# Expert tiles of 32 slots on four column groups of TensorE, with the down product one tile behind

### What is the reference?

```python
h = rms_norm(x, ffn_norm[i])                     # (1024, 1024)
gidx = top_k(softmax(h @ wg1 + bg1), 1)          # one of 4 groups
eidx = top_k(expert logits of that group, 2)     # two of its 8 experts
weight = softmax(ev) * gp
# every one of the 2048 assignments (token, expert):
y = (silu(xe @ w_gate[e]) * (xe @ w_up[e])) @ w_down[e]   # 1024 -> 512 -> 1024
x[token] += weight * y
```

### Which lines change?

A tile has 32 slots (`T = P // 4`), at least two per expert. Rows are gathered as quarters on 128 partitions, and each product runs as four matmuls on four groups of 32 columns; gate and up are one product into one bank. TensorE runs a tile as gate and up of tile g, transposes of the rows of g + 1, down product of tile g - 1, transpose of the hidden values of g. GpSimd gathers into two buffers, and VectorE copies a tile's rows into `x_now` before they are transposed. Results leave through two buffers. The lists of rows are products of one-hot matrices on TensorE. The table in HBM and its scatters are gone. `w_down` comes into its slot in pieces of one row of 1024 per partition, in place of two. The diff, cut:

```diff
-T = P // 2
+T = P // 4
+MOST = 126
...
+        x_rows = [view(E0 + QW * b, QW) for b in range(2)]
+        y_rows = [view(E0 + 512 + QW * b, QW) for b in range(2)]
+        x_now = view(E0 + 1928, QW)
+        xT = view(E0 + 1024, 2, P)
+        gated = view(E0 + 1280, P)
+        hidden = view(E0 + 1408, P)
+        hiddenT = view(E0 + 1536, P)
...
-                        sp.dma_start(wslot[b][2].rearrange("p (h c) n -> p h (c n)", h=2),
-                                     one.rearrange("a (h p c) n -> p (a h) (c n)", p=P, h=2)
+                        sp.dma_start(wslot[b][2], one.rearrange("a (c p) n -> p (a c) n", p=P)
                                      ).then_inc(w_in_sem[2][b], 16)
...
+                    for e in range(RING):
+                        for k in range(3):
+                            load_weights(e, e, k)
...
+                    downs = sp.to_reg(tiles_through + 1)
...
+                GATE_UP, LIST, TURN, HTURN, DOWN = 0, 2, 4, 5, 6
+                for c in range(2 * NT):
+                    if c % NT == 0:
+                        pe.wait_ge(one_hots, 2 * l + c // NT + 1)
+                    for q in range(4):
+                        last = nc.tensor.matmul(psum[T * q:T * (q + 1), BANK * LIST:BANK * LIST + NG],
+                                                at_row[:, c, :], at_tile[:, c, :],
+                                                start=c == 0, stop=c == 2 * NT - 1)
+                last.then_inc(listed, 1)
+                def turn_rows(count):
+                    pe.wait_ge(m.staged, count)
+                    turn(lambda k: x_now[:, P * k:P * (k + 1)], TURN, 2, m.turned)
                 turn_rows(1)
...
+                def gate_up(count, b):
+                    pe.wait_ge(m.xT_kept, count)
                     for k in range(KD):
...
+                        for q in range(4):
+                            last = nc.tensor.matmul(psum[T * q:T * (q + 1), BANK * GATE_UP:BANK * GATE_UP + 2 * QF],
+                                                    xT[:, k % 2, T * (k // 2):T * (k // 2 + 1)],
+                                                    pair_of[b][:, :, k, QF * q:QF * (q + 1)],
                                                     start=k == 0, stop=k == KD - 1)
...
+                    last.then_inc(m.gate_up, 1)
+                def down(count, b):
+                    pe.wait_ge(m.hid_kept, count)
+                    pe.wait_ge(m.y_kept, count)
+                    for c in range(KF):
+                        for q in range(4):
+                            last = nc.tensor.matmul(psum[T * q:T * (q + 1), BANK * DOWN:BANK * DOWN + QW],
+                                                    hiddenT[:, T * c:T * (c + 1)],
+                                                    wslot[b][2][:, c, QW * q:QW * (q + 1)],
+                                                    start=c == 0, stop=c == KF - 1)
+                    last.then_inc(m.down, 1)
+                def tile(g, b, down_slot, down_landed, landed=None):
+                    here, next_ = pe.to_reg(g + 1), pe.to_reg(g + 2)
+                    if landed:
+                        for k in range(2):
+                            pe.wait_ge(w_in_sem[k][b], landed)
+                    gate_up(here, b)
+                    turn_rows(next_)
+                    pe.wait_ge(w_in_sem[2][down_slot], down_landed)
+                    down(here, down_slot)
+                    pe.wait_ge(m.hidden, here)
+                    turn(lambda k: hidden, HTURN, 1, m.hid_turned)
+                def loads(b, turn_of_slot):
+                    return NE // RING * l + (l if b < NE % RING else 0) + turn_of_slot + 1
                 def expert(e, b, turn_of_slot):
...
+                    prev = (b - 1) % RING if not isinstance(e, int) or e > 0 else b
+                    landed = [loads(b, turn_of_slot), loads(prev, turn_of_slot - (prev > b))]
+                    tiles = pe.value_load(meta[0:1, ds(e, 1), 0:1], min_val=2, max_val=MAX_TILES)
+                    before = pe.value_load(meta[0:1, ds(e, 1), 1:2], min_val=0, max_val=MOST)
+                    own, of_prev = (pe.to_reg(16 * n) for n in landed)
+                    tile(before, b, prev, of_prev, own)
+                    with pe.Fori(1, tiles) as j:
+                        tile(before + j, b, b, own)
+                expert(0, 0, 0)
+                with pe.Fori(0, (NE - 2) // RING) as er:
+                    for j in range(RING):
+                        expert(er * RING + j + 1, (j + 1) % RING, er + (j + 1) // RING)
+                expert(NE - 1, (NE - 1) % RING, (NE - 1) // RING)
+                last = pe.value_load(total[0:1, 0:1], min_val=1, max_val=MOST)
+                b = (NE - 1) % RING
+                pe.wait_ge(w_in_sem[2][b], 16 * (NE // RING + 1) * (l + 1))
+                down(pe.to_reg(last + 1), b)
                 end_phase(pe, f"moe{l}")
             moe(0)
...
+                act.wait_ge(lists, once)
+                tiles = act.value_load(total[0:1, 0:1], min_val=1, max_val=MOST)
+                def keep_y(g):
+                    act.wait_ge(m.down, act.to_reg(g + 1))
+                    act.wait_ge(m.scattered[0], act.to_reg(((g + 1) >> 1) * 16 + 16))
+                    act.wait_ge(m.scattered[1], act.to_reg((g >> 1) * 16 + 16))
+                    at = ((g + 1) & 1) * QW + (E0 + 512)
+                    nc.scalar.activation(arena[:, ds(at, QW)], bank(6)[:, 0:QW], ACT.Copy).then_inc(m.y_kept, 1)
                 with act.Fori(0, tiles) as g:
...
+                    act.wait_ge(m.gate_up, g + 1)
+                    nc.scalar.activation(gated, bank(0)[:, 0:QF], ACT.Silu).then_inc(m.silu, 1)
+                    keep_y(g)
+                    act.wait_ge(m.hid_turned, g + 1)
+                    nc.scalar.activation(hiddenT, bank(5)[:, 0:P], ACT.Copy).then_inc(m.hid_kept, 1)
+                keep_y(tiles)
+                nc.scalar.activation(gated[:, 0:1], gated[:, 0:1], ACT.Copy).then_inc(m.y_kept, 1)
...
+                pos_k, base_k, tile_k, row_k, at_k = (t16[:, j, :] for j in range(5))
+                r(nc.vector.tensor_scalar(ntile, cnt, 1.0 / T, 31.0 / 64, ALU.mult, ALU.add))
+                r(nc.vector.tensor_scalar(ntile, ntile, ROUND, None, ALU.add))
+                r(nc.vector.tensor_scalar(ntile, ntile, -ROUND, 2.0, ALU.add, ALU.max))
+                r(nc.vector.tensor_tensor_scan(out=upto, data0=ones[:, 0:NE], data1=ntile, initial=0.0,
                                                op0=ALU.mult, op1=ALU.add))
...
+                tt(tmpc, upto, ntile, ALU.subtract)
+                for k in range(2):
+                    tt(hot_pos[:, NT * k:NT * (k + 1), :], hots[:, NT * k:NT * (k + 1), :], pos, ALU.mult)
+                red(pos_k, hot_pos, ALU.add)
+                tt(hot_pos, hots, tmpc.unsqueeze(1).to_broadcast([P, 2 * NT, NE]), ALU.mult)
+                red(base_k, hot_pos, ALU.add)
+                r(nc.vector.tensor_scalar(tile_k, pos_k, 1.0 / T, -31.0 / 64, ALU.mult, ALU.add))
+                r(nc.vector.tensor_scalar(tile_k, tile_k, ROUND, None, ALU.add))
+                r(nc.vector.tensor_scalar(tile_k, tile_k, -ROUND, None, ALU.add))
+                r(nc.vector.scalar_tensor_tensor(out=row_k, in0=tile_k, scalar=-float(T), in1=pos_k, op0=ALU.mult,
+                                                 op1=ALU.add))
+                tt(at_k, tile_k, base_k, ALU.add)
+                tt(at_row, const[:, C_IOTA:C_IOTA + T].unsqueeze(1).to_broadcast([P, 2 * NT, T]),
+                   row_k.unsqueeze(2).to_broadcast([P, 2 * NT, T]), ALU.is_equal)
+                tt(at_row, at_row, const[:, C_ROW:C_ROW + 2 * NT].unsqueeze(2).to_broadcast([P, 2 * NT, T]), ALU.mult)
+                for k in range(2):
+                    nc.vector.tensor_tensor(out=at_tile[:, NT * k:NT * (k + 1), :],
+                                            in0=const[:, C_IOTA:C_IOTA + NG].unsqueeze(1).to_broadcast([P, NT, NG]),
+                                            in1=at_k[:, NT * k:NT * (k + 1)].unsqueeze(2).to_broadcast([P, NT, NG]),
+                                            op=ALU.is_equal).then_inc(one_hots, 1)
...
+                dve.wait_ge(listed, once)
+                found, quarter = bank(2)[:, 0:NG], const[:, C_QUARTER:C_QUARTER + 1]
+                r(nc.vector.tensor_scalar(empty_at, found, 0.0, NO_SLOT, ALU.is_equal, ALU.mult))
+                r(nc.vector.scalar_tensor_tensor(out=row_at, in0=found, scalar=-1.0, in1=empty_at, op0=ALU.add,
+                                                 op1=ALU.add))
+                r(nc.vector.tensor_scalar(scatter_all, row_at, 4.0, quarter, ALU.mult, ALU.add))
+                r(nc.vector.tensor_copy(row_int, row_at))
+                r(nc.vector.tensor_scalar(even_int, row_int, -2, None, ALU.bitwise_and))
+                r(nc.vector.tensor_copy(row_at, even_int))
+                nc.vector.memset(hiddenT, 0.0)
+                nc.vector.memset(view(E0, 4, QW), 0.0)
```

(154 more changed lines are left out.)

145 lines of the change are left out of this document (29 added, 116 removed).

### What did one profiled run look like?

One profiled execution on the slowest core, in us unless ns is written; L12 is line 12 of the kernel. 1 busy time (PEld: TensorE's weight loads), 2 busy tenths in 40 slices (PEclk: granted clock), 3 DMA queues, 4 the chain that ended last, 5 costly groups with the idle time before them and its releaser, 6 DMA issues. The chain is left out here.

```text
span 2449.1 us, 33536 instructions
## 1 busy us (share of the span) xinstructions
PE 2149.0 (88%) x12006; PEld 1265.4 (52%) x12007; DVE 656.3 (27%) x1290; ACT 431.4 (18%) x1169; POOL 321.3 (13%) x643
## 2 busy tenths in 40 slices
PE   5999999999977299999899995999919999999992
PEld 2444555555544165666566653444516666666651
DVE  0344555555553200000000005143231000010003
ACT  1222233333331011111111112121001111111110
POOL 0000000000000322222122220000032222222220
PEclk9999999999988599999999996999959999999996
DMA  8756566455306299978997307000058969999996
GB/s 271 250 212 234 206 215 215 172 181 187 132 9 263 98 421 419 412 286 372 413 422 305 145 34 300 0 3 35 26 191 345 380 256 406 383 375 375 405 417 255
DMA packets 143322, 613.67 MB, mean 251 GB/s; under 512 B 26764, under 2 KB 29332, under 8 KB 108448
## 3 DMA queue, kind: packets, MB, share of 16 engines
q1 hardware_dynamic: 112688, 572.18, 59.0%
q0 software_dynamic: 17344, 33.88, 3.7%
q10 hardware_dynamic: 13232, 6.82, 1.0%
HBM read 592.34 MB, written 40.14 MB: 258 GB/s over the span
## 5 line engine op out<-in xcount | busy, mean ns | idle before, releaser
L806 PE MATMUL psum<-arena 128*64 128x256 f32 x6272 | 708.1, 384 | 19.0 <-DMA arena<-in_w_up 16.6
L806 PEld LDWEIGHTS psum<-arena 128*64 128x64 f32 x6272 | 538.9, 139 | 211.3 <-issue 78.1
L666 PE MATMUL psum<-arena 128*128 128x512 f32 x1024 | 454.3, 597 | 0.9 <-DVE arena L1150 0.9
L834 PE MATMUL psum<-arena 128*64 128x512 f32 x1568 | 358.1, 597 | 25.7 <-ACT arena L1077 25.7
L1450 DVE TENSOR_TENSOR arena<-arena,psum 128x128 f32<-128x128 f32 x196 | 47.5, 284 | 1061.8 <-PE psum L806 1061.8
L666 PEld LDWEIGHTS psum<-arena 128*128 128x128 f32 x1024 | 192.1, 192 | 221.7 <-issue 221.6
L591 PE MATMUL psum<-const,arena 128*128 128x128 f32 x724 | 126.7, 307 | 112.2 <-DMA arena<-normed,gather_now 77.0
L834 PEld LDWEIGHTS psum<-arena 128*64 128x64 f32 x1568 | 123.8, 136 | 192.3 <-issue 192.3
L591 PEld LDWEIGHTS psum<-const,arena 128*128 128x128 f32 x724 | 88.5, 146 | 174.7 <-issue 148.0
L610 PE MATMUL psum<-const,arena 128*128 128x128 f32 x608 | 92.3, 288 | 65.4 <-DVE arena L1117 24.6
L1553 POOL DMA_INDIRECT expert_out<-arena,scatter_now x102 | 105.6, 1035 | 331.4 <-ACT arena L1080 320.4
(11 more groups left out here) (141 smaller groups left out, 1292.1 us busy)
## 6 DMA issues: line engine op xcount, KB each, us to landing
arena<-in_w_gate SPq DMA_DIRECT2D x64, 2048.0 KB, 10.3
arena<-in_w_up SPq DMA_DIRECT2D x64, 2048.0 KB, 10.9
arena<-in_w_down SPq DMA_DIRECT2D x64, 2048.0 KB, 10.7
arena<-in_w_qkv SPq DMA_DIRECT2D x48, 2048.0 KB, 8.3
arena<-in_w_o SPq DMA_DIRECT2D x14, 2048.0 KB, 8.0
arena<-expert_out SPq DMA_DIRECT2D x16, 1024.0 KB, 10.0
arena<-in_x SPq DMA_DIRECT2D x4, 1024.0 KB, 13.0
normed<-arena ACTq DMA_DIRECT2D x8, 512.0 KB, 7.5
```

Of the source, the lines that this page charges most:

```text
L666: last = nc.tensor.matmul(product_bank(unit), src[:, c, :], w_ring[loaded % RING][:, c, :], start=c == 0, stop=c == KD - 1)
L806: last = nc.tensor.matmul(psum[T * h:T * (h + 1), BANK * at:BANK * at + HF], xT[:, k % 4, T * (k // 4):T * (k // 4 + 1)], w[:, k, HF * h:H ...
L834: last = nc.tensor.matmul(psum[T * h:T * (h + 1), BANK * DOWN:BANK * (DOWN + 1)], hiddenT[:, c, T * n:T * (n + 1)], wd[:, 2 * n + c, BANK ...
```

### What were the times without the change?

| | |
|---|---|
| median of 3 runs | 2454.77 us (2451.25 to 2462.72) |
| profiled execution, its span | 2450.84 us, 2449.1 us |
| TensorE busy | 2149.0 us (88%) |
| VectorE, ScalarE, GpSimd busy | 656.3, 431.4, 321.3 us |
| HBM read, written | 592.34 MB, 40.14 MB |
| gate and up matmuls (L806), 64 a tile | 6272 records, 708.1 us busy |
| down matmuls (L834), 16 a tile | 1568 records, 358.1 us busy |
| first gate product in layer 0 and in layer 1, at | 842.23 us, 1839.57 us |
| start of the last down product in layer 0, in layer 1 | 1461.23 us, 2399.83 us |

### Faster or slower?

Change in run time: -3.0%.

The kernel takes 2383.36 us (median of 4 runs, 2378.81 to 2384.09) against 2453.01 before: the ratio is 0.9697, 95% interval 0.9677 to 0.9717, so some 3% faster, 70 us between the two medians. The profiled execution has a span of 2382.3 us against 2449.1. The forecast was 2285 us.

A forecast was written before the change was run, and what follows sets the result against it. TensorE bound the kernel before; after the change weight loads would, 478 us of loads ending layer 0 near 831 + 12 + 478 + 15 = 1336 us. About 195 us saved, less 25 given back, gave 2285 us, range 2225 to 2385.

The forecast's parts named there:

- Four column groups overlap as two do: TensorE's products in an expert tile: four overlapping groups halve the tile to 3.6 + 1.8, plus 0.5 for transposes, about 6.0 us.
- The rival, four groups no faster than two: TensorE's expert tiles: a tile still costs 11.3 us and 162 of them end near 3130 us; no separate chance given.
- The waits for SiLU and the product of gate and up fall behind the down product of the tile before: TensorE within a tile: waits for SiLU and product are hidden behind the previous tile's down product; no separate size given.
- Some 162 tiles in place of 98: Expert loops: 128 full tiles of 32 plus about half a tile per expert; TensorE time falls from 1156 us to 972.
- Now the weights bind: Expert loops: 29 experts still to load, 182 MB, with rows about 199 MB, taking 478 us at 416 GB/s.
- Both engines near their limits will not overlap perfectly: TensorE and DMA: imperfect overlap, and TensorE's clock may fall where it waits; 25 us of the saving given back.
- The lists are built about 11 us earlier per layer: List building: loses 22 us of scatters and table load, adds perhaps 10 us of one-hots and products; loop starts 11 us earlier.
- Layer 0 would end near 1336 us and layer 1 near 2335: Layer ends: 1336 us in place of 1465 and 2335 in place of 2404, about 195 us saved.
- GpSimd needs about 5 us a tile: GpSimd (POOL) in the expert loops: about 5 us a tile by its present spacings, just under TensorE's 6.0 us.

### Why was the forecast too low by 98 us?

The main cause of the small gain: the change makes a tile of TensorE 1.9 times shorter (6.08 us in place of 11.8) but runs 176 tiles in place of 98, 15 of them empty, so TensorE's sum goes from 98 x 11.8 = 1156 us only to 176 x 6.08 = 1070. Taking the empty tiles out gives little by itself, as the light experts then wait for their weights. Without the empty tiles the kernel took 2363 us, with the experts in a mixed order 2357, and with both 2270, where 2383 is the kernel as changed. The two hide one another: 20 + 27 us apart, 113 together. In the two loops over the experts alone it is 12 + 25 us apart and 104 together; the forecast had these loops at 505 us each, and they took 588.9 and 547.3.

- *Four column groups overlap as two do, so a tile costs about 6.0 us.* Right: 6.08 us, and 6.4 to 6.9 us at most first tiles of an expert, which the forecast left out. The rival, four groups no faster than two, with 3130 us, did not come about: a record of the gate and up product takes 56 ns in place of 110.
- *The waits for SiLU and the product of gate and up fall behind the down product of the tile before.* Right: TensorE idled 1.7 us in all before its down products.
- *Some 162 tiles in place of 98.* Wrong, and the first step that failed. The half tile per expert was right (161 from the counts), but the change sets at least two tiles per expert, as the loop over the further tiles runs at least once. This stood in the diff and wasn't put into the sum: 176 tiles, 14 x 6.1 = 85 us more. In a mixed order of light and heavy experts the 15 empty tiles cost 87 us, 79 of them in the loops. This step alone doesn't explain the miss: without the empty tiles the kernel still took 2363 us, 78 above the forecast.
- *Now the weights bind, so a layer's loop is the 478 us of its loads plus 12 and 15 at its ends, with TensorE's smaller sum hidden.* Wrong, and the second step: it takes a layer for one sum per engine, and that comes near only if light and heavy experts alternate. In layer 0 the first eight experts have under 32 assignments each, and the last six hold 29 of 80 tiles. With a ring of three experts the loads can't run further ahead of TensorE than that. With the empty tiles gone, the sixth to ninth expert followed one another every 15.3 to 15.9 us, with TensorE busy 65% at a granted clock of 0.81 over a stretch of 100 us, and at the end of the same loop the DMA share was 0.11. In the kernel as changed the empty second tiles fill most of those waits, so late weights cost it only 24 us of its loops (1136 us against 1112 with half of each load left out).
- *Both engines near their limits will not overlap perfectly, 25 us given back.* Not borne out as a fixed cost: it follows the order. With at least one tile the old order cost 94 us (2363 against 2270). In the mixed order TensorE waited 1.3 us for weights before its gate products, and the time was that of the old order with half of the weights left out (2276).
- *The lists are built about 11 us earlier per layer.* Right: 52.0 to 37.5 us and 51.8 to 41.1, 25 us in the two.
- *Layer 0 would end near 1336 us and layer 1 near 2335.* They ended at 1425.8 and 2337.2. The second agrees by chance: layer 1 was reckoned from its start in the kernel before, without the 129 us that layer 0 was to save, though the sum of what is saved had both. Without the empty tiles and in the mixed order they end at 1345.2 and 2221.9 us, and the time, 2270 us, lies within 15 us of the 2285 forecast. The forecast was that of a kernel without the empty tiles and with its experts in a balanced order.
- *GpSimd needs about 5 us a tile and stays just under TensorE.* Right that it stays under, with the size too high: each copy of a list column and its transfer take about 2.0 us, twice a tile, so about 4.0 of 6.08 us. Of TensorE's waits before the gate products, only 2.2 us in all were for rows.

One part is left open. The attention stage before the first loop, whose work isn't changed, took 9 us longer in the profiled execution (799.4 us to its last logits against 790.3). The traces show where: the products of the kernel after are 2.0 us behind those of the kernel before at the 300th, 4.7 at the 400th, still 4.7 at the 1300th, 6.3 at the 1400th and 9.0 at the 2700th. The first two of these steps lie at 143 to 177 us and at 423 to 446 us, where the granted clock is lower. The stretch from 400 to 450 us in the kernel before, the kernel after, and the kernel with the mixed order and one tile:

```profile
400.00:450.00 50.00, 47.77 (x217) 27.79 (x214) 27.46 (x51) 16.61 (x50) 0.00 (x0) 1.00 0.57 194
```

```profile
400.00:450.00 50.00, 48.06 (x200) 27.70 (x199) 26.09 (x48) 16.00 (x46) 0.00 (x0) 0.97 0.54 188
```

```profile
400.00:450.00 50.00, 47.76 (x213) 27.55 (x214) 26.99 (x50) 17.11 (x51) 0.00 (x0) 1.00 0.56 190
```

The granted clock is 1.00, 0.97 and 1.00 there (from 150 to 200 us likewise), and the third kernel keeps within 0.4 us of the first from the 300th product on and reaches its last logits at 790.8 us. So up to 9 us of a difference between two of these kernels may come from that stage alone; why the clock falls there wasn't tried. It is a small part of what the order and the empty tiles do together, 104 us in the loops.

### What carries over to other kernels?

- Count the iterations after a change of tile size from the data, with every minimum and rounding that the control flow needs. A loop that must run once turns into work for every group that doesn't need it.
- Where a stream of weights feeds groups of unlike size, compare TensorE and DMA group by group, over as many groups as the ring holds, not per layer; no run here changed the length of the ring. The order of the groups can be worth as much as the work: the same bytes and the same tiles took 2363 us in one order and 2270 us in another.
- When two limits lie close together, test them in pairs. Either correction alone gave 20 or 27 us here and would have been called a side matter; together they gave 113.

### What did the runs show of the hardware?

- Going from two to four column groups halved the time of a float32 product of 256 columns: 110 ns a record, then 56 ns, at a granted clock of 1.00 in both. The loads of the 128 x 32 stationary operands are hidden behind the products, 3.18 us of loads in the 3.59 us of 64 records:

```profile
1101.65 3.18 PEld L818 LDWEIGHTS psum<-arena 128*32 128x32 f32 x64
```

- Short waits cost TensorE twice. In the run with one tile and the old order, it idled 6.7 to 8.1 us for weights before the first products of three experts in a row, and these then took 5.3 to 6.1 us in place of 3.66, at a granted clock of 0.81 over the 100 us around them (a mix of the levels 1.2 and 2.4 GHz). The Trainium skill, TensorE: Matmul & The Clock Gate, section Part 1 (The HAM clock gate), says that the default state is throttled and activity releases it; this trace agrees, with 0.81 in the stretch that holds these waits and 1.00 in the next 100 us, which have none.
